# Block 2: the gates of the sparse attention's branch multiplied inside the MLA and GLA stages, one per head, and kept on chip

### What does this kernel compute?

```python
h = rmsnorm(x, attn_norm_g[l])
(cq, ..., gr, gate_pre) = jnp.split(h @ w_in[l], split_points, axis=-1)
...
gates = jax.nn.sigmoid(gate_pre).reshape(b, s, N_BRANCH_2, d)
branches = (o_mla, o_conv, o_dsa, o_gla)
merged = gates[:, :, 0, :] * (branches[0] @ w_branch[l, 0])
for n in range(1, N_BRANCH_2):
    merged = merged + gates[:, :, n, :] * (branches[n] @ w_branch[l, n])
x = x + merged @ w_out[l]
```

### What does the change do?

The eight mA products of branch 2 move: one goes to the end of each MLA head's turn and one to the end of each GLA head's, ahead of the wait for the head's values. Their sigmoids are written to `GATE2`, which is memory of `x_sb` that block 2 uses only at its end. The last merge stage then has the mB products alone. The weight blocks are put in the new order; their number is the same, as is every product.

```diff
+        GATE2 = OUT2
...
             def merge2(n, j):
 
                 hi, lo = {0: OMS, 1: OCS, 2: OSS, 3: GGS}[n]
-                product(b2, ("mA", n, j), hn2, T2)
+                if n != 2:
+                    product(b2, ("mA", n, j), hn2, T2)
...
                     merge2(1, 2 * h + 1)
+                    product(b2, ("mA", 2, h), hn2, T2)
                     pe.wait_ge(*s2["tr"].upto(("m", h)))
                     values2("m", h, VM)
...
                     merge2(0, 2 * g + 1)
+                    product(b2, ("mA", 2, MLA_HEADS + g), hn2, T2)
                     pe.wait_ge(*s2["att"].upto(g))
                     values2("g", g, GV)
...
             def merge_sigmoid2(n, j):
                 act.wait_ge(*b2.full(("mA", n, j)))
                 seq = MERGE2.index(n) * KT + j
-                if seq >= 2:
+                if n != 2 and seq >= 2:
                     act.wait_ge(*s2["y"].upto((MERGE2[(seq - 2) // KT], (seq - 2) % KT)))
-                op(SGM[:, j % 2, :], b2.of(("mA", n, j))[:, 0:T2], ACT.Sigmoid, b2.free(("mA", n, j)))
+                op(SGM[:, j % 2, :] if n != 2 else GATE2[:, j, :], b2.of(("mA", n, j))[:, 0:T2], ACT.Sigmoid, b2.free(("mA", n, j)))
...
                     merge_sigmoid2(1, 2 * h + 1)
+                    merge_sigmoid2(2, h)
...
                     merge_sigmoid2(0, 2 * g + 1)
+                    merge_sigmoid2(2, MLA_HEADS + g)
...
                 for j in range(KT):
-                    merge_sigmoid2(2, j)
+                    feed(b2, ("mB", 2, j))
...
-                V.tensor_tensor(dst, SGM[:, j % 2, :], b2.of(("mB", n, j))[:, 0:T2], ALU.mult).then_inc(*b2.free(("mB", n, j)))
+                V.tensor_tensor(dst, SGM[:, j % 2, :] if n != 2 else GATE2[:, j, :], b2.of(("mB", n, j))[:, 0:T2], ALU.mult).then_inc(*b2.free(("mB", n, j)))
...
                     merge_two(1, 2 * h + 1)
+                    low(b2, ("mA", 2, h), 2)
...
                     merge_two(0, 2 * g + 1)
+                    low(b2, ("mA", 2, MLA_HEADS + g), 2)
```

More of the change, by code:

```diff
@@ L2062, in weights2 @@
             for j in range(KT):
-                b += tile_blocks(w_in[l], IN2["mg"] + branch * D_MODEL + j * P) + tile_blocks(w_branch[l, branch], j * P)
+                if branch != 2:
+                    b += tile_blocks(w_in[l], IN2["mg"] + branch * D_MODEL + j * P)
+                b += tile_blocks(w_branch[l, branch], j * P)
+                if branch in MERGE2[:2] and j % 2:
+                    b += tile_blocks(w_in[l], IN2["mg"] + 2 * D_MODEL + (MERGE2.index(branch) * 4 + j // 2) * P)
         for j in range(KT):
```

### What did one profiled run look like?

The page is one execution under the profiler, slowest core; times in us unless marked ns, Lnnn a source line. Parts: engine busy times, 40 slices in busy tenths (PEclk is TensorE's granted clock), DMA queues, the critical chain, the costliest instruction groups (busy, mean ns, idle before and its releaser), DMA issues.

```text
span 2614.1 us, 50282 instructions
## 1 busy us (share of the span) xinstructions
PE 2467.3 (94%) x18862; PEld 2347.4 (90%) x18862; DVE 1817.2 (70%) x3451; ACT 1357.5 (52%) x2238; POOL 419.8 (16%) x548
## 2 busy tenths in 40 slices
PE   7999998999999999998999998989999998999998
PEld 7999997898999998997888997988989988889998
DVE  6698856666865689855776765876766568667664
ACT  5645555855544654455755545544443455455433
POOL 0000003617930000003617930000000000000000
PEclk9999999999999999998999998988999999899999
DMA  6432342344454433342344453422545543234553
GB/s 214 154 114 98 114 146 90 104 146 146 169 172 159 163 112 105 106 153 90 114 142 149 170 180 128 152 98 97 172 152 185 186 146 129 90 120 143 189 185 130
DMA packets 100432, 366.76 MB, mean 140 GB/s; under 512 B 11632, under 2 KB 12144, under 8 KB 99824
## 3 DMA queue, kind: packets, MB, share of 16 engines
q1 hardware_dynamic: 100208, 363.69, 41.3%
HBM read 362.60 MB, written 1.05 MB: 139 GB/s over the span
## 4 chain that ended last, share of the span: by engine, by line
PE 62%; DVE 16%; POOL 10%; DVEq 4%; ACT 3%; issue 3%; ACTq 1%; DMA 1%; SPq 0%; POOLq 0%
PE psum L450 61%; POOL ring_lo L1958 10%; DVE ring_lo L1282 4%; ACT arena L852 1%; DVE arena L1316 1%; DVE arena L1324 1%; ACT ring_hi L865 1%; DMA ring<-w 1%; PE psum L527 1%; DVEq L1753 1%; DVEq L1262 1%; DVE arena L1414 1%; DVE arena_r L1270 1%; DVE arena L1335 1%; DVE arena L1332 0%
## 5 line engine op out<-in xcount | busy, mean ns | idle before, releaser
L450 PE MATMUL psum<-hn_hi,ring_hi 128*128 128x272 f32 (+2 forms) x3936 | 1173.2, 299 | 46.1 <-ACT hn_hi L852 20.6
L450 PE MATMUL psum<-hn_hi,ring_lo 128*128 128x272 f32 (+2 forms) x3936 | 1141.0, 291 | 0.0
L450 PE MATMUL psum<-hn_lo,ring_hi 128*128 128x272 f32 (+2 forms) x3936 | 1104.4, 288 | 0.0
L450 PEld LDWEIGHTS psum<-hn_hi,ring_hi 128*128 128x128 f32 x3936 | 770.6, 196 | 80.3 <-issue 54.0
L865 ACT ACTIVATE ring_hi<-ring 128x1024 fp32r<-128x1024 f32 x684 | 712.8, 1055 | 221.2 <-DMA ring<-w 190.5
L1282 DVE TENSOR_TENSOR ring_lo<-ring,ring_hi 128x1024 fp32r<-128x1024 f32 x548 | 668.3, 1228 | 218.8 <-ACT ring_hi L865 180.5
L450 PEld LDWEIGHTS psum<-hn_hi,ring_lo 128*128 128x128 f32 x3936 | 770.0, 196 | 0.0
L450 PEld LDWEIGHTS psum<-hn_lo,ring_hi 128*128 128x128 f32 x3936 | 748.4, 193 | 1.7
L852 ACT ACTIVATE arena<-psum 128x272 f32<-128x272 f32 (+10 forms) x722 | 251.5, 366 | 717.7 <-PE psum L450 609.1
L1958 POOL TENSOR_TENSOR ring_lo<-ring,ring_hi 128x256 fp32r<-128x256 f32 x544 | 419.6, 808 | 1103.4 <-ACT ring_hi L865 1103.4
L450 PE MATMUL psum<-arena_r,ring_hi 128*128 128x256 f32 (+2 forms) x2996 | 556.2, 286 | 19.7 <-DVEq L1262 10.1
(11 more groups left out here) (152 smaller groups left out, 1466.0 us busy)
## 6 DMA issues: line engine op xcount, KB each, us to landing
ring<-w SPq DMA_DIRECT2D x684, 512.0 KB, 3.3
cst<-consts SPq DMA_DIRECT2D x1, 2120.0 KB, 14.7
x_sb<-x_meta SPq DMA_DIRECT2D x1, 1088.0 KB, 4.9
out<-x_sb SPq DMA_DIRECT2D x1, 1024.0 KB, 4.8
arena<-lam SPq DMA_DIRECT2D x1, 256.0 KB, 4.3
par_sb<-par SPq DMA_DIRECT2D x1, 193.0 KB, 4.8
pos_sb<-positions SPq DMA_DIRECT2D x1, 128.0 KB, 6.5
cst<-consts SPq DMA_DIRECT2D x1, 65.5 KB, 4.8
```

Of the source, the lines that this page charges most:

```text
L450: i = nc.tensor.matmul(out_, lhsT=lhsT, rhs=rhs, start=first, stop=last)
```

### How fast was the old version?

| | before |
|---|---|
| median time | 2616.6 us |
| profiled execution, its time | 2615.89 us |
| its span | 2614.1 us |
| mean granted TensorE clock | 0.968 |
| PE busy | 2467.3 us (94%), 18862 matmuls |
| DVE busy | 1817.2 us (70%) |
| ACT busy | 1357.5 us (52%) |
| weights read | `ring<-w` x684, 512.0 KB each, 3.3 us to landing |
| chain that ended last | PE 62%, DVE 16%, POOL 10% |

### What was predicted before the run?

The prediction took TensorE to bound the kernel, also in the last merge stage. Per layer 11.1 - 2.9 - 2 + 2.5 = 8.7 us, 17.4 us for two, took 2616.6 us to 2634 us, range 2622 to 2645 us.

### Did it help?

Run time went up by 0.69%.

The kernel is slower: 2634.64 us, the median of four runs (2632.07 to 2637.02), against 2616.44 us for the kernel before in the same comparison. The ratio is 1.0069 with a 95% interval of 1.0056 to 1.0082, so 18.2 us are lost.

The account below looks back on a forecast made before the run.

Parts of the forecast that it names:

- VectorE would need 17.7 us: Last merge stage: 8 x 1.76 us plus about three slabs from the branch's output; `Y2S` whole 11.8 us earlier.
- waits of 2.9 us in the MLA stage: MLA stage: the moved products fill TensorE's waits of 1.08 and 1.77 us, taking 2.9 us off the loss per layer.
- a rising clock would give back 2 us more: MLA stage: granted clock is 0.79, and denser work may give back some 2 us, taken off the loss per layer.
- 2.5 us for that bank and for a lower clock after the idle last stage: Added per layer: 2.5 us for a lower clock after the idle last stage and a bank an open head holds.
- the sum: Loss per layer: 11.1 - 2.9 - 2 + 2.5 = 8.7 us, or 17.4 us for two layers.
- The way to the other side: MLA and GLA stages: clock rises to nearly full, returns up to 6.7 us and more per layer, near 2610 us; faster 0.06.

### Why was the prediction right, and which terms were off?

- Forecast: 2634 us, as TensorE's work moves out of a stage where it never waits into stages where it waits little. Measured: 2634.64 us against 2616.44 us before. The main cause of the loss is that VectorE sets the length of the last merge stage once its gate products are gone: 22.9 us of TensorE work per layer left the end of the mixer, and only 11.7 and 11.0 us of time came back there (first and second layer), while the stages that received it got 20.5 and 21.0 us longer. That VectorE sets it is shown by two comparisons. With VectorE's addition left out of that stage, and nothing else changed, the kernel took 2628.41 us, 6.2 us less, and the end of the mixer was 3.5 us shorter in each layer. With only four gates moved, into the MLA heads, the kernel took 2615.06 us where the light tiles were the first four of the last stage, and 2620.4 us where they were the last four.
- Forecast: VectorE would need 17.7 us, from 8 tiles of 1.76 us and three slabs of weights, and `Y2S`, the split input of "wo", would be whole 11.8 us earlier after the branch's output. Measured: 16.9 us, with two slabs, and 12.6 us earlier. That step held; the size was off by one slab.
- Forecast: the moved products would fill waits of 2.9 us in the MLA stage and nothing in the GLA stage. This is the step that was wrong in its size. The waits of 1.08 and 1.77 us did vanish, but in the two stages together TensorE sat idle as long as before: 5.7 us of the first layer before and after, 6.0 and 5.8 us in the second. Two other waits grew. The sum of the squares of each pair of GLA heads now waits 1.65 us, and 0.94 us before, as the moved gate product stands last, without its branch product to fill the time; no term of the forecast had these 1.4 us. With four gates moved into the GLA heads alone, these stages got 12.8 and 13.2 us longer for 11.4 us of work. And the next MLA head's scores now wait 2.38 us for a PSUM bank. In the trace after:

```profile
1726.38 1.65 PE L451 MATMUL psum<-arena 96*128 96x128 f32 x4 [2.38 <-DVE arena_r L1276]
```

- Forecast: a rising clock would give back 2 us more. The two stages hid 2.4 and 1.9 us of the 22.9 us. As the idle time stayed the same to 0.2 us, nearly all of it is the clock, by an estimate from these numbers 2.4 and 1.8 us. The granted clock of the MLA stage rose from 0.80 to 0.95, and from 0.82 to 0.88 in the second layer. This term was about right.
- Forecast: 2.5 us for that bank and for a lower clock after the idle last stage. Both came. With one more bank taken per MLA head, the eighth bank behind the one that two heads share for their output is wanted by the scores themselves, directly behind the values, where before a gate product wanted it later and waited 0.90 us (0.32 us in the second layer): 1.5 to 2.1 us more. The clock at 1.2 GHz behind the last stage costs about 2 us. Together 3.5 to 4.1 us.
- Between the halves of the last stage's first branch product TensorE now waits 0.94 us for the branch's output, which a gate product hid before. It is no further cost, as the 12.6 us are counted from that output on. What the sum left out is the way to that output: from the first merge of the DSA stage it took 31.8 us, 32.9 us before, in the first layer, where the granted clock of that stage went from 0.95 to 1.00; in the second neither changed.
- The sum was 8.7 us per layer; the traces have 8.8 and 10.0 us. That the total fits better than its terms is partly chance: a slab too many, against waits that were not filled and costs set low or left out.
- The way to the other side was a clock that rises in both receiving stages. It rose in the MLA stage; the GLA stage had 0.89 before and has 0.84 in the first layer and 0.91 in the second. Its low stretches may come from the many small matmuls of 32 rows, which the change leaves as they are. That is read from where the stretches lie and was not tested.

### What carries over to other kernels?

Before filler work is moved out of a stage, count what the other engines still need there once it is gone: the time that can come back is the distance between what the busiest engine needed and what the next one then needs, here 3.58 against 1.76 us per tile, less the slabs that stay, and not the 2.86 us of the moved product. A tile that keeps its product needs 2.90 us of VectorE, so each such tile lets VectorE catch up by only 0.68 us. A stage that receives work gives back only its own waits, and these only where the moved product does not bring a new one: put last in a head's turn, it has nothing behind it that fills the wait for ScalarE, and it takes one more PSUM bank. If some of it is moved, the lightened tiles should come first in a stage, so that the slower engine can catch up behind the full ones.

### What did the runs show of the hardware?

- In the last merge stage three matmuls of 256 columns take 0.35 us at 2.4 GHz and 0.64 us at 1.2 GHz (0.21 us each). The Trainium skill, "TensorE: Matmul & The Clock Gate", section "Wait — 56ns, not 53.3ns?", has N/1.2 GHz and N/2.4 GHz + 2.5 ns between the starts of back-to-back matmuls, which makes an estimate of 213 and 109 ns for 256 columns; the trace agrees at the lower clock and has 0.12 us at the higher one, where the measurement decides.
- With the gates of tiles 0 to 3 moved into the MLA heads, TensorE kept a granted clock of 1.00 from the first merge of the last stage to the eighth wo tile, where it was busy for 39.20 of 40.77 us. With tiles 4 to 7 moved it had 0.92, busy for 39.84 of 43.71 us. The low stretch came with four waits in a row for `Y2S`, 3.8 us together, and seven threes of matmuls behind the last wait still took 0.64 us instead of 0.35 us, some 2 us more.
